# Moving a weight subtract from VectorE to GpSimd at four stage boundaries, reordering ScalarE around it, and filling two TensorE gaps with matmuls of constants

**Trace summary.** The page is one execution under the profiler, slowest core; times in us unless marked ns, Lnnn a source line. Parts: engine busy times, 40 slices in busy tenths (PEclk is TensorE's granted clock), DMA queues, the critical chain, the costliest instruction groups (busy, mean ns, idle before and its releaser), DMA issues.

```text
span 1950.1 us, 24716 instructions
## 1 busy us (share of the span) xinstructions
PE 1909.4 (98%) x9804; PEld 1592.3 (82%) x9804; DVE 824.0 (42%) x1366; ACT 783.3 (40%) x1179; POOL 681.5 (35%) x217
## 2 busy tenths in 40 slices
PE   6998999999999999999999999999999999999999
PEld 4666988888897779888888897778898898888887
DVE  5996621111266474612111377756552352122122
ACT  6665432222345462523222256755454342122221
POOL 3993043434301210243343313222123403434442
PEclk9999999999999999999999999999999999999999
DMA  5211264222221211332322312111122322222322
GB/s 191 68 42 66 76 122 102 101 89 105 89 90 49 81 44 47 106 108 87 108 104 90 108 56 87 66 49 60 44 82 92 114 82 107 96 99 87 108 81 92
DMA packets 30510, 169.40 MB, mean 87 GB/s; under 512 B 3755, under 2 KB 6092, under 8 KB 13516
## 3 DMA queue, kind: packets, MB, share of 16 engines
q1 hardware_dynamic: 30412, 168.01, 25.8%
HBM read 162.22 MB, written 5.77 MB: 86 GB/s over the span
## 4 chain that ended last, share of the span: by engine, by line
PE 88%; DVE 5%; ACT 4%; POOL 2%; issue 1%; DMA 1%; SPq 0%; POOLq 0%; DVEq 0%; ACTq 0%
PE ps L2113 61%; PE ps L2136 8%; PE ps L2474 4%; PE ps L2541 3%; PE ps L2227 2%; POOL wlo L535 1%; PE ps L2638 1%; PE ps L2198 1%; ACT whi L626 1%; PE ps L2659 1%; DVE wlo L1279 1%; PE ps L2363 1%; PE ps L2380 1%; PE ps L2381 1%; PE ps L2398 1%
## 5 line engine op out<-in xcount | busy, mean ns | idle before, releaser
L535 POOL TENSOR_TENSOR wlo<-wraw,whi 128x2048 fp32r<-128x2048 f32 (+4 forms) x138 | 570.5, 4134 | 1192.1 <-ACT whi L626 1160.3
L626 ACT ACTIVATE whi<-wraw 128x2048 fp32r<-128x2048 f32 (+4 forms) x154 | 268.1, 1741 | 372.1 <-PE ps L2113 348.8
L2113 PE MATMUL ps<-xh,whi 128*128 128x512 f32 x980 | 386.7, 395 | 5.8 <-DVE xl L1259 4.3
L2113 PE MATMUL ps<-xl,whi 128*128 128x512 f32 x980 | 382.0, 390 | 0.0
L2113 PE MATMUL ps<-xh,wlo 128*128 128x512 f32 x980 | 381.9, 390 | 0.0
L2113 PE MATMUL ps<-hh,whi 128*128 128x512 f32 x752 | 295.3, 393 | 5.9 <-DVE hl L1514 5.7
L2113 PE MATMUL ps<-hh,wlo 128*128 128x512 f32 x752 | 293.1, 390 | 0.0
L2113 PE MATMUL ps<-hl,whi 128*128 128x512 f32 x752 | 293.1, 390 | 0.0
L2113 PEld LDWEIGHTS ps<-xh,whi 128*128 128x128 f32 x980 | 184.4, 188 | 48.3 <-issue 8.7
L2113 PEld LDWEIGHTS ps<-xl,whi 128*128 128x128 f32 x980 | 184.4, 188 | 39.3 <-issue 1.9
L2113 PEld LDWEIGHTS ps<-xh,wlo 128*128 128x128 f32 x980 | 184.3, 188 | 38.5
(11 more groups left out here) (351 smaller groups left out, 2958.0 us busy)
## 6 DMA issues: line engine op xcount, KB each, us to landing
wraw<-stream SPq DMA_DIRECT2D x132, 1024.0 KB, 4.8
wraw<-stream SPq DMA_DIRECT2D x12, 768.0 KB, 4.1
wraw<-stream SPq DMA_DIRECT2D x6, 384.0 KB, 3.2
resid<-x SPq DMA_DIRECT2D x4, 512.0 KB, 5.1
wraw<-stream SPq DMA_DIRECT2D x8, 256.0 KB, 3.0
branch_scratch<-RS SPq DMA_DIRECT2D x8, 256.0 KB, 2.0
wraw<-stream SPq DMA_DIRECT2D x4, 512.0 KB, 3.7
rel_scratch<-E SPq DMA_DIRECT2D x8, 192.0 KB, 8.9
```

Source lines behind the costliest of these rows:

```text
L535: pool.tensor_tensor(lo[:, 0:w], wraw[:, p, 0:w], hi[:, 0:w], ALU.subtract).then_inc(lo_ready, 1)
L626: act.activation(weights(c)[0][:, 0:w], wraw[:, p, 0:w], ACT.Copy).then_inc(hi_ready, 1)
L2113: ins = pe.matmul(ps[:, bank + n, :], wt[:, w], xt[:, k0 + k, :], start=k == 0 and q == 0, stop=k == k_tiles - 1 and q == 2)
```

**Old kernel.**

- median of 3 runs: 1952.64 us (1952.09 to 1953.35)
- profiled execution: 1951.87 us, its span 1950.1 us
- mean granted PE clock: 0.999
- PE busy: 1909.4 us, 98% of the span
- DVE, ACT, POOL busy: 824.0, 783.3, 681.5 us
- chain that ended last: PE 88%, DVE 5%, ACT 4%, POOL 2%

**Reference program.**

```python
for layer in range(DEPTH):                       # 2 layers
    hn = rms_norm(h, mix_pre_g[layer])
    m = conformer_conv(hn, ...) if layer == 0 else mla_attention(hn, ...)
    h = h + rms_norm(m, mix_post_g[layer])
    f = squared_relu_mlp(rms_norm(h, ffn_pre_g[layer]), w_ff1[layer], w_ff2[layer])
    h = h + rms_norm(f, ffn_post_g[layer])

def conformer_conv(h, w_pw1, ..., w_pw2, b_pw2):
    a, gate = split(h @ w_pw1 + b_pw1)
    u = a * sigmoid(gate)
    u = depthwise_conv(u, w_dw) + b_dw           # 31 taps
    u = silu(layer_norm(u, ln_g, ln_b))
    return u @ w_pw2 + b_pw2
```

**Patch.**

- `BY_DVE` keeps only last and last+1 at the first four boundaries (all three at OUT). POOL makes the low part of last+2 there: its loop gets a break at that chunk, and it waits for `lo_ready` to reach the count of all chunks before it.
- ACT's `boundary` makes the square of the last output tiles' second half (`post_square(3, 1)`) directly behind the high parts 0 to 5, then the high parts 6 and 7, and only then the high part of chunk last+2 (`head(last + 2)`), which stood ahead of the square. The second root (`post_root_of(1)`) follows as before.
- DVE's `boundary` loses `weights_low(last + 2)`.
- PE gets `stay_awake(bank, times)`: matmuls of the identity with 256 columns of constants in plain float32, whose result nobody reads. Six of them follow the first sum of squares; eleven stand ahead of the first chunk of `pw2`, behind a wait for its PSUM pair that the projection had to make anyway.

```diff
@@ -102,7 +102,7 @@
 
 MIX0, FFN0, MIX1, FFN1, OUT = range(5)
 LAST = (START["ffn_0"] - 1, START["latent"] - 1, START["ffn_1"] - 1, START["sk"] - 1, START["ffn_2"] - 1)
-BY_DVE = {c + i for c in LAST for i in range(3)} | {START["latent"] + 2, START["uq"], START["ffn_2"] + 2}
+BY_DVE = {c + i for c in LAST for i in range(3 if c == LAST[OUT] else 2)} | {START["latent"] + 2, START["uq"], START["ffn_2"] + 2}
 
 
 STAGE_NO, SQUARES0, READS0, SQUARES, STAT_BANKS, ROOTS_BEFORE, READS_BEFORE = {}, {}, {}, {}, {}, {}, {}
@@ -585,10 +585,12 @@
                     pool.wait_ge(o_ready, t)
                 pool.tensor_tensor(both_new, v_new[0], v_new[1], ALU.add).then_inc(new_joined, 1)
 
-            for c, n in runs(DT + 2, N_CHUNK, [c + i for c in LAST for i in (0, 3)] +
+            for c, n in runs(DT + 2, N_CHUNK, [c + i for c in LAST for i in (0, 2, 3)] +
                              [START["side"] + i for i in range(2 * TT + 1)] + [START["uq"] + 1, START["w_out"], START["w_out"] + 1, START["ffn_2"] + 3]):
                 if c in BY_DVE:
                     continue
+                if c - 2 in LAST:
+                    pool.wait_ge(lo_ready, c)
                 if c == START["w_out"]:
                     out_rest()
                     continue
@@ -704,10 +706,10 @@
                 post_square(2, 1)
                 for j in range(6):
                     high(0, j, 0)
-                head(last + 2)
                 post_square(3, 1)
                 for j in range(6, DT):
                     high(0, j, 0)
+                head(last + 2)
                 post_root_of(1)
                 if i == FFN0:
                     for j in range(DT):
@@ -1347,7 +1349,6 @@
                 add(3, 0)
                 for j in range(4, DT):
                     low(0, j, 0)
-                weights_low(last + 2)
                 if i == FFN0:
                     for j in range(DT):
                         low(1, j, 0)
@@ -2199,9 +2200,15 @@
                                             start=k == 0 and q == 0, stop=k == k_tiles - 1 and q == 2)
                 ins.then_inc(chunk_done, 1)
 
+            def stay_awake(bank, times):
+
+                for n in range(times):
+                    pe.matmul(ps[:, bank, 0:2 * P], ident, K[:, 0:2 * P], start=True, stop=True)
+
             pe.wait_ge(ones_loaded, 16)
             pe.wait_ge(squares_added, 1)
             pe.matmul(ps[:, SUMS, :], ones, Y[:, 0, :], start=True, stop=True).then_inc(squares_summed, DT)
+            stay_awake(TAP_BANK[1], 6)
             c0 = START["pw1"]
             ready = operand("mix0_pre")
 
@@ -2265,6 +2272,8 @@
             rest_sum(DT - 1).then_inc(rest_summed, 1)
             rest_square(DT - 1)
             c0 = START["pw2"]
+            pe.wait_ge(pair_free[0], DT // 2)
+            stay_awake(pair(c0), 11)
             project(c0, hh, hl, need=operand("ln"))
 
             def distance_bias():
```

**Estimate beforehand.** PE, busy 98% of the span, was taken as the bound. Boundaries +13.7 and pw2 -0.7 gave +13.0: 1951.87 became 1964.9, and with the median 0.77 higher, 1965.6 us; range 1962.0 to 1972.0.

**After the run.** Change in run time: +0.87%.

| | before | after |
|---|---|---|
| median of 4 runs | 1952.99 us (1952.09 to 1953.97) | 1969.80 us (1968.55 to 1971.35) |
| ratio to before, 95% interval | | 1.0087 (1.0075 to 1.0099) |
| profiled execution, its span | 1951.87, 1950.1 | 1968.55, 1966.8 |
| mean granted PE clock | 0.999 | 0.996 |
| half-speed stretches of PE behind the start | 1 (before pw2) | 4 (one at each of the four boundaries) |

Slower by 16.8 us; the forecast was 13.0 slower. The time lies in the range, but it is that of the second rival: the clock fell in all four new waits.

What follows compares the result with a forecast made beforehand.

Steps and rivals of the forecast that it cites:

- second rival: PE's clock falls in two or more of the new boundary waits: +16.0 to +19.0, 1968.6 to 1971.6 us; chance 0.20.
- The four boundaries: MIX0, FFN0, MIX1, FFN1: PE goes on later, behind ACT's late copy and POOL's subtract: +3.50, +3.58, +3.31, +3.31.
- FFN0: Boundary where DVE is the bound: its first low part of the second operand ends behind POOL's subtract, delaying PE too, +3.58.
- DVE held by POOL: At the boundaries, DVE's instructions with two SBUF operands stand until POOL's subtract ends; scales with one PSUM operand run.
- The square ahead of the copy: At the boundaries: removes PE's wait for squares (0.80 at MIX0, 0.6 elsewhere), but PE then waits at last+2; worth nothing.
- Constants ahead of pw2: Eleven matmuls in PE's idle time before pw2 keep the clock up: -0.7, between 0 and -1.5.
- At the start: Six matmuls of constants behind the first sum: 0, since the start's chain does not go through PE.
- The clock in the new waits: Clock falls in the four boundary waits of 4.1: taken as 0, with 0 to 6.0 as the ends.
- The bound of 6.0: Upper end for the clock in the four new waits: 4 falls x 1.5 each.
- Slack behind the boundaries: Later slack takes the shift back, so the time stays about the same; little expected, chance 0.03.

Runs made afterwards that it cites:

- e3: The kernel after with nine matmuls of constants added in each of the four boundary waits of PE; 1964.54 us, ratio to before 1.0065.
- e2: The kernel after with ACT's copy of last+2 back ahead of the square and the last two high parts; 1966.78 us, ratio 1.0079.
- e9: The kernel after with POOL's subtract of last+2 replaced by a write of zeros, that low part left out of the products; 1954.57 us.
- e4: The kernel before with only the eleven matmuls of constants ahead of pw2 added; 1951.42 us, ratio 0.9994.
- e6: The kernel before with only the six matmuls of constants at the start added; 1952.08 us.
- e8: The kernel after, unedited, profiled a second time; 1970.92 us.
- e5: The kernel after with POOL's subtract of last+2 cut into four instructions of 512 columns; 1973.68 us.
- e1: The kernel after with the low part of last+2 given back to DVE, ACT's late copy and constants kept; 1955.27 us, ratio 1.0017.

**Why the prediction came out as it did.**

- **The four boundaries (+3.50, +3.58, +3.31, +3.31): right.** With the clock kept up (e3) they are 3.51, 3.43, 3.31 and 3.32. The relay of row ends (add, two high parts, copy, subtract, PE) was the right way to size them. POOL took 4.52 instead of 4.60, which is most of the 0.1 by which the chain is shorter.
- **FFN0: right in mechanism and size.** The first low part took 3.77 for "about 4" and DVE's pace set PE's. The measured 3.43 lies 0.15 under the step of 3.58: the relay to POOL's end was 0.1 shorter here too, and the first low part ended 0.28 behind POOL for 0.35.
- **DVE held by POOL: right.** The add took 3.53 for "about 3", the scales went through. e2 shows it on the low parts, and e9 that a write by POOL does not hold them.
- **The square ahead of the copy, worth nothing: right.** PE waits 3.86 where 4.1 was expected, and 0.80 for the squares is gone: it is a wait that changed its name.
- **Constants ahead of pw2, -0.7: right** (-0.69 from the taps to MIX0 in the kernel after, -0.74 in e4). The eleven took 4.9 where I had 4.3 from the pace of the sums of squares, so PE idles 1.0 and not 1.5 behind them; it waits for DVE either way. **At the start, 0: right** as far as one run shows (e6).
- **The clock in the new waits, taken as 0: wrong.** Measured 1.3 + 0 + 1.5 + 1.5 = 4.2, and 6.1 in e8. The failing sentence is "I take 0, since the one fall in the trace came later into its idle time". The row before pw2 told *when* the clock fell in one idle time, 5.3 in. It did not tell how short an idle time can be and still be followed by a fall, and it was not a fixed moment either: before pw2 in e6 the clock fell 3.1 into the same 5.72, and over all the traces a fall came between 2.1 and 5.3 behind the start of the idle time. I read it as if the clock were safe as long as PE resumes before that moment; in the kernel after three of four falls came when PE had already resumed, and in e2 idle times of 2.85 and 2.86 brought two falls in three. The lower rows, 0.8 and 1.8, were the nearer ones only in the sense of being rows without a fall; between 1.8 and 5.7 the trace of before had no idle time that began at the full clock, and the forecast should have stood in the middle of 0 and 6.0 rather than at its end. The second rival had the mechanism right, at a chance of 0.20 that was too low. The time lies in the stated range only because its upper end was drawn at that rival; between the profiled executions the sum fell 3.7 short (16.7 for 13.0), and this term alone is 4.2.
- **The bound of 6.0 for it was not a bound.** It took one stretch of 3.4 per fall; e8 has stretches of 6.8, which cost 2.3 and 2.4. It was luck that FFN0, which the bound counts at 1.5, pays nothing: 6.1 in e8 for a bound of 6.0.
- **Slack behind the boundaries: nearly none, right.** Of 17.0, 0.3 came back.

What stays open: why one idle time of 2.86 is followed by a fall and another of the same length is not, and what decides between a stretch of 3.4 and one of 6.8. On the second the traces have a pattern that no run tests: of the seventeen falls behind an idle time, the six that came 0.9 to 3.1 before PE resumed were followed by 6.8, and the eleven that came at most 0.4 before, or after it, by 3.4.

**What to carry to other kernels.**

When a step goes to a slower engine, follow the relay to the end: here the change took the subtract off DVE, and yet its 4.5 in place of 2.3, behind a copy that also moved, became PE's start. A new idle time of PE of a few microseconds can have a second price behind it, the clock (here 1.3 to 2.4 each), unless another engine paces PE there or PE is given something to do meanwhile; from a trace with one fall, take the range of idle times between the longest without and the shortest with one as unknown, and not the moment of that fall. And cutting the work of one of two engines that hold each other up into pieces did not relieve them here: they then took turns, and the piece that PE waited for ended later (e5).

**What the runs showed of the hardware that was not expected.**

- The granted clock can fall after PE has resumed: at 586.97, 798.60 and 1160.40 PE had been multiplying for 0.4, 0.6 and 1.2.
- Idle times of PE at these places and what followed: 1.1 four times without a fall (e9), 1.5 four times without (e1), 2.85 to 2.86 twice with and once without (e2), 3.35 once with (e2), 3.86 to 3.88 eight times with (the kernel after and e8), 4.85 to 5.20 four times with (e5).
- A stretch at half the clock lasted 3.4 or 6.8 in these traces, behind the same wait in two runs of the same kernel.
- A fall cost nothing where PE runs behind another engine (FFN0: -0.03): PE's waits for DVE there shrank from 1.7 (e3) to 0.6 (the kernel after) and to none (e8).
- DVE and POOL, both reading two SBUF operands, take turns one instruction at a time (add 1.51, piece 1.27 to 1.71; e2: POOL 4.80 where a low part of DVE began 0.07 ahead of it), while DVE runs at its usual length beside a write by POOL (five low parts in 2.08).
